# The turnings of a hybrid decoder trunk: from TensorE transposes to transposing DMAs

### What is the reference?

```python
def hybrid_layer(x, ...):
    h = rms_norm(x, g_pre)
    proj = h @ w_in
    (aq, ak, av, ag, rq, rk, rv, rg, cb, cc, cx, cg, merge) = jnp.split(proj, ...)
    ya = sliding_window_attention(aq, ak, av, sinks, rel_bias, valid) * jax.nn.silu(ag)
    yr = retention(rq, rk, rv, valid, pos) * jax.nn.silu(rg)
    yc = short_conv_mixer(cb, cc, cx, conv_w, valid) * jax.nn.silu(cg)
    branches = jnp.stack([ya, yr, yc], axis=2)
    branch_out = jnp.einsum('blgc,gcd->blgd', branches, w_branch)
    gates = jax.nn.sigmoid(merge.reshape(B, Lp, 3, D_MODEL))
    mixed = jnp.sum(gates * branch_out, axis=2) @ w_out
    return x + rms_norm(mixed, g_post)
```

### What does the change do?

From the second chunk on (`c.r >= 1`, never for meta tokens, and not for the softmax of the first block of a sequence) the five turnings are transposing DMAs from SBUF to SBUF, issued by SyncE in its one queue: hD (input), pD (softmax), aD and rD (results), kD (rotated keys, one head of all blocks at a time, into a new tile kt4). Three semaphores for each kind take their ends by turns. The results land in slots of the ring of bf16 tiles, which has 11 in place of 15. PSUM banks and ScalarE's copies of these turnings fall away. Semaphores for weights are 12 in place of 16 each. The planner gives the new pieces positions of their own, and PV comes 7.5 units after pD is placed in place of 2.41 after PT. The bias rows are kept in bf16 in DRAM and loaded by SyncE.

```diff
+       'hD': 0.3,
+       'pD': 2.8,
+       'pDPV': 7.5,
+       'aD': 0.8,
+       'aDg': 2.6,
+       'kD': 0.2,
+       'kDr': 1.8,
+       'rD': 0.6,
+       'rDg': 2.6}
+TURN = {"nT": 1, "PT": 1, "yaT": 1, "yrT": 1, "rkT": 1}
+DMA_OF = {"nT": "hD", "PT": "pD", "yaT": "aD", "yrT": "rD", "rkT": "kD"}
+
+
+def turn_of(kind, c, a):
+
+    if c.meta or c.r < TURN[kind] or (kind == "PT" and c.k == 0 and a[0] == 0):
+        return kind
+    return DMA_OF[kind]
...
+            if turn_of("nT", c, b) == "hD":
+                put(q + b * step + LAG["hD"], "hD", c, b)
+            else:
+                put(q + b * step, "nT", c, b)
+                put(q + b * step + .1, "hTe", c, b)
 
...
+                if nm == "rk" and turn_of("rkT", c, t) == "kD":
+                    put(p + LAG["kD"], "kD", c, t)
...
-                p += LAG["PT"]
-                put(p, "PT", c, (b, g))
-                put(p + .1, "pte", c, (b, g))
-                p += LAG["PV"]
+                if turn_of("PT", c, (b, g)) == "pD":
+                    put(p + LAG["pD"], "pD", c, (b, g))
+                    p += LAG["pDPV"]
+                else:
+                    p += LAG["PT"]
+                    put(p, "PT", c, (b, g))
+                    put(p + .1, "pte", c, (b, g))
+                    p += LAG["PV"]
                 put(p, "PV", c, (b, g))
...
-N_WSEM = 16
+N_WSEM = 12
+N_TURN = 3
...
-    G_h = nc.dram_tensor("Gscr", [8, 384], F32)
+    G_h = nc.dram_tensor("Gscr", [8, 384], BF16)
...
-    NF, NK, NX = 11, 15, 5
+    NF, NK, NX = 11, 11, 5
...
+        "aD": lambda c, a: [ends(c, "yag", a)],
+        "rD": lambda c, a: [ends(c, "yrg", a)],
...
+        def landed(key):
+
+            j = rank[key] - 1
+            return d_turn[key[0]][j % N_TURN], 16 * (j // N_TURN + 1)
...
-                    pe.wait_ge(*at("hTe", c, c.nb - 1))
+                    for b in range(c.nb):
+                        pe.wait_ge(*turned("nT", c, b, "hTe"))
...
-                    kt = kb[k_of.of[("kte", c.i, a, 0)][0]]
                     vv = Vm if c.meta else big["Vr"]
-                    pe.wait_ge(*at("kte", c, a))
+                    if turn_of("rkT", c, a) == "rkT":
+                        kt = kb[k_of.of[("kte", c.i, a, 0)][0]]
+                        pe.wait_ge(*at("kte", c, a))
+                    else:
+                        kt = kt4[:, a, :]
+                        for h in range(4):
+                            pe.wait_ge(*landed(("kD", c.i, h)))
...
+                    if turn_of("yaT", c, a) == "aD":
+                        y = kb[k_of.of[("aD", c.i, a, 0)][0]][:, :]
+                    else:
+                        y = ps[bank.of[("yaT", c.i, a, 0)][0]].bitcast(BF16)[:, 0:4 * r]
+                    e.tensor_tensor(out=x, in0=y.rearrange("p (a b) -> p a b", a=4), in1=x, op=ALU.mult
+                                    ).then_inc(done["yag"], 1)
...
-                elif kind == "bld":
-                    pl.wait_ge(d_L, 16)
-                    e.dma_start(out=brev, in_=bass.AP(G_h, 0, [[1, 128], [384, 8], [1, 256]])).then_inc(d_bias, 16)
...
+            def turn(kind, c, a, out, src):
+
+                d, n = landed((kind, c.i, a))
+                if n > 16:
+                    sp.wait_ge(d, n - 16)
+                e.dma_start_transpose(out=out, in_=src).then_inc(d, 16)
+
...
+                elif kind == "bld":
+                    sp.wait_ge(d_L, 16)
+                    e.dma_start(out=brev, in_=bass.AP(G_h, 0, [[1, 128], [384, 8], [1, 256]])).then_inc(d_bias, 16)
...
+                elif kind == "hD":
+                    hh = hb[h_of.of[("nmul", c.i, a, 0)][0]]
+                    sp.wait_ge(*at("nmul", c, a))
+                    if c.r >= 2:
+                        sp.wait_ge(*at("pj", reals[c.r - 2], ("m", (7, G_ORDER[2]))))
+                    turn(kind, c, a, hT_of(c)[:, :, a * 128:(a + 1) * 128], hh[:, :])
+                elif kind == "pD":
+                    s = pt_of.of[(kind, c.i, a, 0)]
+                    sp.wait_ge(*at("ex", c, a))
+                    sp.wait_ge(*gone(s))
+                    turn(kind, c, a, pT[s[0]][:, :, :], pp[p_of.of[("ex", c.i, a, 0)][0]].rearrange("p a b -> p (a b)"))
+                elif kind == "aD":
+                    s = k_of.of[(kind, c.i, a, 0)]
+                    sp.wait_ge(*at("yae", c, (a, 1)))
+                    sp.wait_ge(*gone(s))
+                    turn(kind, c, a, kb[s[0]][:, :].rearrange("p (a b) -> p a b", a=4),
+                         kb[k_of.of[("yae", c.i, (a, 0), 0)][0]][:, :])
+                elif kind == "rD":
+                    s = k_of.of[(kind, c.i, a, 0)]
+                    sp.wait_ge(*at("rfin", c, a))
+                    sp.wait_ge(*gone(s))
+                    turn(kind, c, a, kb[s[0]][:, :].rearrange("p (a b) -> p a b", a=4),
+                         kb[k_of.of[("rfin", c.i, a, 0)][0]][:, :])
+                elif kind == "kD":
+                    n = NB - last_state(c, reals, NB - 1)
+                    sp.wait_ge(*at("rtB", c, ("rk", a)))
+                    if c.r >= 2 and turn_of("rkT", reals[c.r - 1], 0) == "kD":
+                        q = reals[c.r - 1]
+                        sp.wait_ge(*at("kv", q, NB - 1 - last_state(q, reals, NB - 1)))
+                    turn(kind, c, a, kt4[:, 0:n, a * 128:(a + 1) * 128], big["krT"][:, a, 0:n * 128])
```

More of the change, by code:

```diff
@@ L210 @@
        'out0': 0.36,
-       'out1': 0.42}
+       'out1': 0.42,
+       'hD': 0.3,
[13 more added lines that the diff above has]
+    return DMA_OF[kind]
 RSQRT = 8
@@ L291, in norm @@
             put(q + b * step - LAG["nmul"], "nmul", c, b)
-            put(q + b * step, "nT", c, b)
-            put(q + b * step + .1, "hTe", c, b)
+            if turn_of("nT", c, b) == "hD":
[3 more added lines that the diff above has]
+                put(q + b * step + .1, "hTe", c, b)
     def project(p, nm, t, c):
@@ L428, in make_order @@
                 if g == 1:
-                    q = max(p + LAG["yaT"], at[("ag", 3)] + 2.0) + .01 * b
-                    put(q, "yaT", c, b)
-                    put(q + .1, "yag", c, b)
+                    if turn_of("yaT", c, b) == "aD":
+                        put(p + LAG["aD"], "aD", c, b)
+                        put(max(p + LAG["aD"] + LAG["aDg"], at[("ag", 3)] + 2.0) + .01 * b, "yag", c, b)
+                    else:
+                        q = max(p + LAG["yaT"], at[("ag", 3)] + 2.0) + .01 * b
+                        put(q, "yaT", c, b)
+                        put(q + .1, "yag", c, b)
         for c in lead + [cur]:
@@ L437, in make_order @@
                     p = k0 + (KV_AT if i else FIRST["kv"])[b] - (1.0 if c.meta else 0.0)
-                    put(p, "rkT", c, b)
-                    put(p + LAG["kte"], "kte", c, b)
+                    if turn_of("rkT", c, b) == "rkT":
+                        put(p, "rkT", c, b)
+                        put(p + LAG["kte"], "kte", c, b)
                     p += LAG["kv"]
@@ L460, in make_order @@
                     put(q, "rfin", c, b)
-                    put(q + LAG["yrT"], "yrT", c, b)
-                    put(q + LAG["yrT"] + .1, "yrg", c, b)
+                    if turn_of("yrT", c, b) == "rD":
+                        put(q + LAG["rD"], "rD", c, b)
+                        put(q + LAG["rD"] + LAG["rDg"], "yrg", c, b)
+                    else:
+                        put(q + LAG["yrT"], "yrT", c, b)
+                        put(q + LAG["yrT"] + .1, "yrg", c, b)
         for t in range(4):
@@ L649, in build_program @@
         "kte": lambda c, a: [ends(c, "kv", a)],
+        "aD": lambda c, a: [ends(c, "yag", a)],
+        "rD": lambda c, a: [ends(c, "yrg", a)],
         "rme": lambda c, a: [ends(c, "rO", a)],
-        "rfin": lambda c, a: [ends(c, "yrT", a)],
-        "yae": lambda c, a: [ends(c, "yaT", a[0])] if a[1] == 0 else [],
+        "rfin": lambda c, a: [ends(c, turn_of("yrT", c, a), a)],
+        "yae": lambda c, a: [ends(c, turn_of("yaT", c, a[0]), a[0])] if a[1] == 0 else [],
     })
     km_of = Slots(order, place, 6, {"tme": lambda c, a: [ends(c, "mixe", a)] if c.meta else []})
-    p_of = Slots(order, place, 3, {"ex": lambda c, a: [ends(c, "PT", a)]})
-    pt_of = Slots(order, place, 3, {"pte": lambda c, a: [ends(c, "PV", a)]})
-    h_of = Slots(order, place, 2, {"nmul": lambda c, a: [ends(c, "nT", a)]})
+    p_of = Slots(order, place, 3, {"ex": lambda c, a: [ends(c, turn_of("PT", c, a), a)]})
+    pt_of = Slots(order, place, 3, {"pte": lambda c, a: [ends(c, "PV", a)],
+                                         "pD": lambda c, a: [ends(c, "PV", a)]})
+    h_of = Slots(order, place, 2, {"nmul": lambda c, a: [ends(c, turn_of("nT", c, a), a)]})
     x_of = Slots(order, place, NX, {"xl": lambda c, a: [ends(c, "nmul", a)], "xrl": lambda c, a: [ends(c, "xst", a)]})
@@ L671, in build_program @@
         done = {k: sem("s_" + k) for k in kinds if k not in ("w", "ws", "bg", "xl", "xrl", "xst", "rtl", "gpl", "gql",
```

(46 more changed lines are left out.)

### What does the profiler show before the change?

The page is one execution under the profiler, slowest core; times in us unless marked ns, Lnnn a source line. Parts: engine busy times, 40 slices in busy tenths (PEclk is TensorE's granted clock), DMA queues, the critical chain, the costliest instruction groups (busy, mean ns, idle before and its releaser), DMA issues.

```text
span 2814.4 us, 56489 instructions; the slowest of 8 cores (2801.9 to 2814.4 us)
## 1 busy us (share of the span) xinstructions
PE 2694.5 (96%) x16712; PEld 1348.4 (48%) x17036; DVE 1903.6 (68%) x5043; ACT 1185.6 (42%) x2358; POOL 914.1 (32%) x821
## 2 busy tenths in 40 slices
PE   3799999999999999999999999999999999999996
PEld 2355545445454544544445454544545455454542
DVE  3676767578586766858578586766858577585753
ACT  2344535344353534435344353534435344443422
POOL 1003342433324333332433324332332433224243
PEclk8899999999999999999999999999999999999998
DMA  9969766766678766854545545554545545554352
GB/s 208 179 168 212 228 196 206 216 197 203 189 209 227 208 199 187 222 178 161 193 167 175 177 167 187 180 190 166 198 145 173 201 173 180 180 179 162 140 196 96
DMA packets 129729, 521.82 MB, mean 185 GB/s; under 512 B 15552, under 2 KB 16584, under 8 KB 122120
## 3 DMA queue, kind: packets, MB, share of 16 engines
q1 hardware_dynamic: 121240, 472.49, 50.0%
q0 software_dynamic: 8192, 45.68, 10.7%
HBM read 507.62 MB, written 78.72 MB: 208 GB/s over the span
## 4 chain that ended last, share of the span: by engine, by line
PE 90%; DVE 3%; issue 2%; DMA 2%; another core or an unknown queue 1%; POOL 1%; ACT 0%; SPq 0%; DVEq 0%; POOLq 0%; ACTq 0%
PE ps L888 57%; PE ps L1058 11%; PE ps L1071 8%; PE ps L913 4%; PE ps L948 2%; PE ps L932 1%; DMA w_bf<-wr 1%; PE ps L964 1%; PE ps L901 1%; PE ps L870 1%; PE ps L999 1%; PE ps L975 1%; PE ps L1027 1%; PE ps L986 0%
## 5 line engine op out<-in xcount | busy, mean ns | idle before, releaser
L888 PE MATMUL ps<-hT,wr 128*128 128x512 bf16 x7557 | 1754.5, 380 | 20.6 <-DVE ast L1445 2.4
L888 PEld LDWEIGHTS ps<-hT,wr 128*128 128x128 bf16 x7808 | 741.8, 98 | 843.2 <-issue 23.9
L1164 ACT ACTIVATE k<-ps 128x512 bf16<-128x512 f32 x384 | 228.8, 596 | 635.0 <-PE ps L888 633.3
L1739 POOL TENSOR_TENSOR x<-f,x 128x512 f32<-128x512 f32 (+1 forms) x130 | 183.1, 1423 | 595.4 <-DVE f L1613 595.3
L1587 DVE SCALAR_TENSOR_TENSOR f<-k,ps 128x512 f32<-128x512 bf16 x384 | 255.2, 684 | 162.5 <-PE ps L1058 159.2
L1719 POOL TENSOR_TENSOR f<-f 128x512 f32<-128x512 f32 (+1 forms) x136 | 165.0, 1214 | 503.5 <-DVE f L1587 503.0
L1445 DVE CUSTOM_DVE_ANT_0 f<-ps,bias,nsink 128x256 f32<-128x256 f32 (+2 forms) x520 | 214.6, 469 | 140.0 <-PE ps L932 133.4
L1176 ACT ACTIVATE p<-f,ast 128x256 bf16<-128x256 f32 (+2 forms) x520 | 216.3, 488 | 56.5 <-DVE ast L1445 56.5
L1071 PE MATMUL ps<-wr,mx 128*128 128x512 bf16 x1004 | 228.7, 381 | 4.7 <-POOL mx L1729 3.6
L1729 POOL TENSOR_TENSOR mx<-f 128x512 bf16<-128x512 f32 x128 | 171.8, 1342 | 79.7 <-DVE f L1587 69.4
L1151 ACT ACTIVATE f<-ps 128x512 f32<-128x512 f32 (+1 forms) x204 | 116.0, 571 | 144.8 <-PE ps L888 139.3
(11 more groups left out here) (174 smaller groups left out, 3201.8 us busy)
## 6 DMA issues: line engine op xcount, KB each, us to landing
wr<-w_bf SPq DMA_DIRECT2D x285, 512.0 KB, 4.7
wr<-w_bf SPq DMA_DIRECT2D x120, 768.0 KB, 5.1
wr<-w_bf SPq DMA_DIRECT2D x45, 1024.0 KB, 5.0
wr<-w_bf SPq DMA_DIRECT2D x120, 384.0 KB, 4.8
x<-x SPq DMA_DIRECT2D x64, 512.0 KB, 6.7
x<-xs SPq DMA_DIRECT2D x64, 512.0 KB, 6.5
xs<-x SPq DMA_DIRECT2D x32, 512.0 KB, 7.1
out<-x SPq DMA_DIRECT2D x32, 512.0 KB, 5.2
```

Of the source, the lines that this page charges most:

```text
L888: ins = e.matmul(ps[slot[0]][:, 0:c.W], lhsT=w[:, k, col:col + 128], rhs=x[:, k, 0:c.W], start=(k == 0), stop=(k == 7))
L1164: e.activation(out=k[:, 0:c.W], in_=ps[slot[0]][:, 0:c.W], func=AF.Tanh, scale=0.5).then_inc(done["tme"], 1)
L1739: e.tensor_tensor(out=x[0:r, hs], in0=z[0:r, :], in1=x[0:r, hs], op=ALU.add).then_inc(done["za"], 1)
```

### What were the times without the change?

| what | before |
|---|---|
| time, median of 3 runs | 2809.43 us (2809.03 to 2809.57) |
| profiled execution, span of its slowest core | 2814.4 us (2801.9 to 2814.4 over the cores) |
| TensorE busy | 2694.5 us, 96% |
| VectorE, ScalarE, GpSimd busy | 68%, 42%, 32% |
| chain that ended last | TensorE 90%, VectorE 3%, issue 2%, DMA 2% |
| SyncE's DMA queue | 472.49 MB, 50.0% of the 16 DMA engines |
| granted TensorE clock, mean | 0.990 and 0.989 on the two dies |

### What did the forecast say?

TensorE was taken to bound the kernel: 2809.4 - 177 (transposes) - 20 (bias rows) + 28 (new waits) = 2640 us, range 2600 to 2765; chance of faster 0.82, within 0.2% 0.03, slower 0.15.

### Did it help?

Run time went up by 0.83%.

The changed kernel takes 2835.93 us (median of 11 runs) beside 2809.57 us before; the ratio is 1.0083, with a 95% interval of 1.0051 to 1.0115: slower by 0.8%. The change went the other way than forecast, and outside the range.

The account below looks back on a forecast made before the run.

Parts of the forecast that it names:

- TensorE bounds the kernel, so what leaves its queue comes off the end, provided that nothing new takes its place.: Whole kernel: TensorE, busy 596.25 and 591.39 of 600 us in two stretches, sets the time, so removed work shortens it.
- 177 us for the transposes removed.: TensorE's queue: softmax 74.5 us, input 38.7, retention result 23.2, rotated keys 21.9, attention result 18.6 saved; together 177 us.
- 20 us for the bias rows.: Start of the kernel: loading bias rows by SyncE at half the bytes saves 20 of a 29.2 us wait.
- The DMA engines are busy for 0.73 and 0.52; turned bytes at twice the price add 0.1 to 0.2, which fits.: DMA engines: some 24 turnings every 175 us, about 4.6 MB beside 31 to 36, add 0.1 to 0.2 and fit.
- 28 us of new waits.: TensorE: SyncE's in-order queue and four fewer bf16 ring slots add waits of 28 us.
- The way to the other side: Small packets: 24 turnings at 7 us fill each period, TensorE loses some 15 us in 15 chunks; about 2860 us.

### Why was the prediction wrong?

The main cause of the outcome: in the first layer the transposing DMAs meet DMA engines that are already busy with the float32-to-bf16 cast of weights, and come too late for TensorE. With the turnings on DMA in the second layer alone the kernel took 2750.1 us (ratio 0.9777). With the changed kernel's cast of the second layer's weights left out (that layer then reads the first one's weights) it took 2765 to 2772 us (0.9842), while the kernel before was no quicker without that cast (0.9991). The cast and the turnings each fit beside the weight stream, at DMA shares of 0.72 and 0.78; together they reach 0.88, and five chunks grow from 832 to 890 us. In the second chunk the share is 0.96, and it grows from 182 to 220 us. Over the eight cores it took 178 to 194 us with its turnings left to TensorE and 197 to 232 in the changed kernel; that the rest of the first weights' loads and stores takes the cast's part there is argued from the trace, as no run leaves these loads out.

- **TensorE bounds the kernel, so what leaves its queue comes off the end, provided that nothing new takes its place.** Right in the second layer, where chunks went from 165.8 to about 158.5 us with hardly a wait. In the first layer something took its place.
- **177 us for the transposes removed.** Mis-sized. In the second layer a chunk loses 144 transposes and about 7.3 us, so one costs some 51 ns, and the roughly 2100 removed are worth about 107 us (an estimate). The row of the softmax's transposes gave 81.0 us for 992, or 82 ns each, because the busy time of a short group holds the modelled tail of its last matmul (220 ns for one), which the next group overlaps. Adding up such rows counts that tail once per group. The Trainium skill, "TensorE: Matmul & The Clock Gate", Part 4, puts a 128x128 bf16 transpose at about 275 ns in one kernel's context. The trace here has 220 ns from start to end of one; back to back, the chunk times show a quarter of that. This error alone would not have left the range.
- **20 us for the bias rows.** A little high: with all turnings on TensorE and the bias rows by SyncE the kernel took 2800.92 us, ratio 0.9955, 13 us less. TensorE's wait for them fell from 29.2 to 13.9 us in the changed kernel.
- **The DMA engines are busy for 0.73 and 0.52; turned bytes at twice the price add 0.1 to 0.2, which fits.** This is the step that failed, and not by its price. By packet size, the trace has 7354 us of engine time for 68.7 MB in packets of 256 bytes, 107 us a MB, against 13344 us for 272.4 MB, 49 us a MB, in packets of 4096 bytes before: 2.2 times, and the share rose by 0.14 to 0.23. But 0.72 plus 0.16 is 0.88, and there the median landing of a turned softmax was 7.3 us where it is 5.0 in the second layer, the longest 17.5 in place of 8.8, and SyncE spent up to 11.9 us on one issue. A share below 1 was taken as room; what mattered was how late a DMA with a reader behind it lands. The Trainium skill, "Advanced Engine Details and Errata", X-Bar Transpose (TRN2), says that "TRN2 transpose DMAs are as fast as regular DMAs"; here a turned byte held the engines about twice as long.
- **28 us of new waits.** Far too little, for the same reason. On the slowest core TensorE's idle time from the first chunk's value projection on rose from 56 to 165 us, although the wait for the bias rows in it had fallen by 15, and the granted clock fell from 0.987 to 0.967. After a wait of 3.25 us the next eight matmuls took 3.60 us in place of 1.89. The sum had no term for the clock at all. An estimate of it: 107 us less for transposes and 109 us more idle time leave +2, and this core's span grew by 29, so some 27 us are left for the lower clock.
- **The way to the other side: a turning holds the DMA engines several times longer than its bytes, and "weights come late in every chunk".** The right side and the right resource, but the wrong piece and place: weight loads were hardly waited for (0.3 us in all). It was the softmax (108.8 us), and 102 us of that came in the first layer.

What stays open: whether a turning is late for want of bandwidth or because it stands behind single large packets. The cast's packets of 32768 bytes take 4.0 us each on an engine in the changed kernel (3.4 before). The Trainium skill, "DMA: Bandwidth & Descriptors", Queues, rings and completion order, says that each engine takes turns between its queues by whole packets; no run here cut the cast into smaller ones. The share alone does not settle it: with the turnings by DMA from the third chunk on, two chunks at a share of 0.90 lost 6 us together and the next two, at 0.89, lost 43. SyncE's in-order queue has a part in it as well: the issue of a turned softmax took 2.98 us on average under the cast and 1.47 without it, a larger difference than in the time from the issue's end to the landing (4.60 and 3.93 us); no run gave the turnings a queue of their own. Nor was it shown why cores differ: in the changed kernel chunk 2 took 197 us on core 0, 220 on core 2 and 232 on core 6.

### What carries over to other kernels?

Before work moves to the DMA engines, look at their share stretch by stretch and not as an average: here the same turnings were worth 7 us a chunk at a share of 0.75 and cost 12 us a chunk at 0.88. That is no threshold: chunks at about the same share lost very different times. Background traffic that costs nothing by itself can be what makes the next change fail; turning by DMA only after the cast was done gave 2.2%, with the 0.45% of the bias rows in it. What a short TensorE instruction costs is read from the time of a stretch with and without it, or from start to start, and not from the busy time of its group.

### What did the runs show of the hardware?

- A transposing DMA of a 128x1024 bf16 tile took 5.0 us from issue to landing at the median beside the weight stream, and 1.23 us or more of SyncE's time to issue; half that size (the results) took 4.0 us. In the stretch with a DMA share of 0.88 the issue itself grew to 11.9 us, so SyncE's queue is held up as well.
- Waits cost more than their own length: in chunks 3 to 7 TensorE was idle for 77 of 890 us, where it had been for 5 of 831, and the granted clock was 0.96, where it had been 1.00. After one wait of 3.25 us it was 0.50 for over 3 us.
